# Experts in rising order of size behind five fixed ones, and four down loads requested after the first row gathers

## The edit

The 27 movable experts are ranked by rising count: nine places of two groups come first, then 17 of three, and the one of four last. The arithmetic of `cap` (rows of a place) and `base` (its first row) follows; it has one VectorE instruction more. The down weights of places 0 to 3 are requested behind the wait for the first two row gathers, and not ahead of it.

```diff
-GROUPS = [r for r, n in enumerate([3] * NW + [4] + [3] * 17 + [2] * 9) for _ in range(n)]
+GROUPS = [r for r, n in enumerate([3] * NW + [2] * 9 + [3] * 17 + [4]) for _ in range(n)]
...
-    tie = [65536 * (NW - e) if e < NW else NE - 1 - e for e in range(NE)]
+    tie = [65536 * (e - NW) if e < NW else e for e in range(NE)]
...
+                for p in range(2):
+                    sp.wait_ge(xb_full[p], 16)
                 for e in range(4):
                     load_dn(e, e)
-                for p in range(2):
-                    sp.wait_ge(xb_full[p], 16)
                 load_gu(4, 4)
                 sp.wait_ge(routed, 1)
                 load_dn(4, 4)
...
-                step(dve.tensor_tensor(beats, key.unsqueeze(1)..., key.unsqueeze(2)..., ALU.is_gt))
+                step(dve.tensor_tensor(beats, key.unsqueeze(1)..., key.unsqueeze(2)..., ALU.is_lt))
                 step(dve.tensor_reduce(place, beats, AX, ALU.add))
-                step.mark(dve.tensor_scalar(cap, place, float(NW), float(GRP), ALU.is_equal, ALU.mult))
-                step.mark(dve.tensor_scalar(jump, place, float(NW + 18), float(GRP), ALU.is_ge, ALU.mult))
-                step.mark(dve.tensor_scalar(base, place, float(NW), float(GRP), ALU.is_gt, ALU.mult))
-                step(dve.tensor_scalar(nov, place, -float(NW + 18), 0.0, ALU.add, ALU.max))
-                step.mark(dve.scalar_tensor_tensor(out=cap, in0=cap, scalar=float(3 * GRP), in1=jump, op0=ALU.add, op1=ALU.subtract))
-                step(dve.scalar_tensor_tensor(out=base, in0=place, scalar=float(3 * GRP), in1=base, op0=ALU.mult, op1=ALU.add))
-                step.mark(dve.scalar_tensor_tensor(out=base, in0=nov, scalar=-float(GRP), in1=base, op0=ALU.mult, op1=ALU.add))
+                step.mark(dve.tensor_scalar(cap, place, float(NE - 1), float(GRP), ALU.is_ge, ALU.mult))
+                step.mark(dve.tensor_scalar(jump, place, float(NW), float(GRP), ALU.is_ge, ALU.mult))
+                step.mark(dve.tensor_scalar(base, place, float(NW + 9), float(GRP), ALU.is_ge, ALU.mult))
+                step(dve.tensor_scalar(nov, place, -float(NW), 0.0, ALU.add, ALU.max))
+                step.mark(dve.scalar_tensor_tensor(out=cap, in0=cap, scalar=float(3 * GRP), in1=base, op0=ALU.add, op1=ALU.add))
+                step(dve.tensor_scalar(nov, nov, 9.0, -float(GRP), ALU.min, ALU.mult))
+                step.mark(dve.tensor_tensor(cap, cap, jump, ALU.subtract))
+                step(dve.scalar_tensor_tensor(out=base, in0=place, scalar=float(3 * GRP), in1=nov, op0=ALU.mult, op1=ALU.add))
```

More of the change, by code:

```diff
@@ L2418, in _ @@
                 step(dve.scalar_tensor_tensor(out=key, in0=counts, scalar=float(NE), in1=con("tie"), op0=ALU.mult, op1=ALU.add))
-                step(dve.tensor_tensor(beats, key.unsqueeze(1).broadcast_to([P, NE, NE]), key.unsqueeze(2).broadcast_to([P, NE, NE]), ALU.is_gt))
+                step(dve.tensor_tensor(beats, key.unsqueeze(1).broadcast_to([P, NE, NE]), key.unsqueeze(2).broadcast_to([P, NE, NE]), ALU.is_lt))
                 step(dve.tensor_reduce(place, beats, AX, ALU.add))
-                step.mark(dve.tensor_scalar(cap, place, float(NW), float(GRP), ALU.is_equal, ALU.mult))
-                step.mark(dve.tensor_scalar(jump, place, float(NW + 18), float(GRP), ALU.is_ge, ALU.mult))
-                step.mark(dve.tensor_scalar(base, place, float(NW), float(GRP), ALU.is_gt, ALU.mult))
-                step(dve.tensor_scalar(nov, place, -float(NW + 18), 0.0, ALU.add, ALU.max))
-                step.mark(dve.scalar_tensor_tensor(out=cap, in0=cap, scalar=float(3 * GRP), in1=jump, op0=ALU.add, op1=ALU.subtract))
-                step(dve.scalar_tensor_tensor(out=base, in0=place, scalar=float(3 * GRP), in1=base, op0=ALU.mult, op1=ALU.add))
-                step.mark(dve.scalar_tensor_tensor(out=base, in0=nov, scalar=-float(GRP), in1=base, op0=ALU.mult, op1=ALU.add))
+                step.mark(dve.tensor_scalar(cap, place, float(NE - 1), float(GRP), ALU.is_ge, ALU.mult))
[6 more added lines that the diff above has]
+                step(dve.scalar_tensor_tensor(out=base, in0=place, scalar=float(3 * GRP), in1=nov, op0=ALU.mult, op1=ALU.add))
                 step(dve.tensor_tensor(excess, counts, cap, ALU.subtract))
```

## The program it belongs to

```python
def hier_moe(h, ...):                       # cut to the core
    ...                                     # top_i: two experts of the chosen group, gates: their weights
    def expert_block(args):
        xb, e = args
        hid = jax.nn.silu(xb @ w_eg[e]) * (xb @ w_eu[e])
        return hid @ w_ed[e]
    ...
    y = jnp.einsum('nkd,nk->nd', y_slot, gates)
```

## Baseline

| what | value |
|---|---|
| median of 3 runs | 2698.16 us (2690.39 to 2700.79) |
| profiled execution | 2689.56 us, its span 2687.7 us |
| PE busy | 2392.2 us, 89% of the span |
| DVE / ACT / POOL busy | 1149.1 / 709.4 / 369.5 us |
| chain that ended last | PE 71%, DVE 11%, issue 5%, PEld 4%, ACT 4%, DMA 2% |
| gate/up weights, us to landing | 52 + 12 loads of 2048 KB, 14.2 and 13.5 |
| down weights, us to landing | 64 loads of 1024 KB, 12.2 |
| moved by DMA | 386.19 MB, mean 144 GB/s |

### Profiler output for the unedited kernel

The page is one execution under the profiler, slowest core; times in us unless marked ns, Lnnn a source line. Parts: engine busy times, 40 slices in busy tenths (PEclk is TensorE's granted clock), DMA queues, the critical chain, the costliest instruction groups (busy, mean ns, idle before and its releaser), DMA issues.

```text
span 2687.7 us, 37671 instructions
## 1 busy us (share of the span) xinstructions
PE 2392.2 (89%) x15472; PEld 1395.9 (52%) x15472; DVE 1149.1 (43%) x2152; ACT 709.4 (26%) x1452; POOL 369.5 (14%) x523
## 2 busy tenths in 40 slices
PE   7999997899999968998599999888999999599964
PEld 4644555666666643333365455555566675333323
DVE  3245556743232353332351555575422332633325
ACT  2123444432111331111401244533311032211113
POOL 0003323310000001111100132161100000011111
PEclk9999998899999979999799999988989999699997
DMA  5001001152232148999510100013521311799965
GB/s 173 18 18 28 12 5 36 41 200 82 92 136 87 63 190 312 412 423 405 221 35 4 33 18 6 4 37 122 196 71 40 136 71 63 279 369 415 422 280 193
DMA packets 80715, 386.19 MB, mean 144 GB/s; under 512 B 20638, under 2 KB 27420, under 8 KB 61276
## 3 DMA queue, kind: packets, MB, share of 16 engines
q1 hardware_dynamic: 62380, 304.92, 29.6%
q0 software_dynamic: 17568, 76.57, 7.4%
q10 hardware_dynamic: 576, 2.10, 0.2%
HBM read 352.42 MB, written 40.36 MB: 146 GB/s over the span
## 4 chain that ended last, share of the span: by engine, by line
PE 71%; DVE 11%; issue 5%; PEld 4%; ACT 4%; DMA 2%; POOL 1%; PEldq 1%; POOLq 0%; SPq 0%; DVEq 0%; ACTq 0%
PE ps L707 13%; PE ps L1363 12%; PE ps L1387 6%; PE ps L1277 4%; PE ps L765 4%; PE ps L845 4%; PEld ps L707 4%; PE ps L857 2%; PE ps L873 2%; PE ps L1043 2%; PE ps L823 2%; PE ps L1349 2%; PE ps L976 1%; DVE nmax L1954 1%; DVE arena L2053 1%
## 5 line engine op out<-in xcount | busy, mean ns | idle before, releaser
L707 PE MATMUL ps<-arena,ring 128*128 128x352 f32 x1704 | 509.7, 462 | 1.9 <-ACTq L459 1.0
L707 PEld LDWEIGHTS ps<-arena,ring 128*128 128x128 f32 x1704 | 325.6, 191 | 183.7 <-issue 5.0
L1363 PE MATMUL ps<-arena 128*32 128x512 f32 x2304 | 322.5, 614 | 25.6 <-issue 19.9
L2496 DVE COPY arena<-ps 128x1024 f32<-128x1024 f32 x44 | 53.9, 1224 | 342.6 <-PE ps L1349 342.6
L1363 PEld LDWEIGHTS ps<-arena 128*32 128x32 f32 x2304 | 93.3, 113 | 195.2 <-issue 195.2
L1387 PE MATMUL ps<-arena 128*32 128x512 f32 x1408 | 160.2, 595 | 3.8 <-ACT arena L1765 3.8
L845 PE MATMUL ps<-arena 96*128 96x512 f32 (+3 forms) x384 | 146.1, 490 | 0.0
L2635 POOL DMA_INDIRECT arena<-xrow,arena x46 | 47.2, 1026 | 600.8 <-DVE arena L2471 322.1
L1535 ACT ACTIVATE ring<-ps 128x512 f32<-128x512 f32 (+2 forms) x192 | 87.1, 490 | 123.8 <-PE ps L857 123.8
L1277 PE MATMUL ps<-arena,ring 128*128 128x352 f32 x384 | 117.7, 463 | 1.6 <-DVE arena L2329 1.6
L1043 PE MATMUL ps<-consts,arena 128*128 128x128 f32 x640 | 99.4, 295 | 19.4 <-ACT arena L1650 10.4
(11 more groups left out here) (436 smaller groups left out, 3620.7 us busy)
## 6 DMA issues: line engine op xcount, KB each, us to landing
arena<-in_w_gu SPq DMA_DIRECT2D x52, 2048.0 KB, 14.2
arena<-in_w_dn SPq DMA_DIRECT2D x64, 1024.0 KB, 12.2
ring<-in_ring SPq DMA_DIRECT2D x56, 512.0 KB, 3.6
ring<-in_w_gu SPq DMA_DIRECT2D x12, 2048.0 KB, 13.5
arena<-yrow SPq DMA_DIRECT2D x16, 1024.0 KB, 7.6
arena<-in_mem_k SPq DMA_DIRECT2D x16, 512.0 KB, 7.1
arena<-in_mem_v SPq DMA_DIRECT2D x16, 512.0 KB, 10.1
xrow<-arena SPq DMA_DIRECT2D x16, 512.0 KB, 7.8
```

Source lines behind the costliest of these rows:

```text
L707: mm = pe.matmul(ps[:, (j % 2) * NCH + c, 0:CH], ring[:, j // per, (j % per) * units + k, :], src[:, k, tok], start=k == k0, stop=k == uni ...
L1363: mm = pe.matmul(ps[r, 2 + n % 2, :], xb_t[:, n % 2, k, r], w_gu[e % NW][:, k, :], start=k == 0, stop=k == KT - 1, skip_group_check=True)
L2496: dve.tensor_copy(xb_t[:, n % 2, :, :], xt_ps).then_inc(tx_evac, 1)
```

## Expected

Full transfers at 425 GB/s were taken to bound the expert stage, its bytes unchanged; earlier freed slots give 2 us a layer, smaller terms cancelling or 0.2 us, so 4 us in two layers: 2694 us, between 2679 and 2711.

## Timing with the edit

The edit cost 0.72% of the run time.

| what | before | with the change |
|---|---|---|
| median | 2697.05 us (2689.9 to 2700.79, 9 runs) | 2715.08 us (2705.7 to 2722.8, 9 runs) |
| ratio, 95% interval | 1 | 1.0072 [1.0055, 1.009] |
| profiled execution, span | 2689.56, 2687.7 us | 2715.08, 2713.2 us |
| expert stage, layer 1 / layer 2 | 280.5 / 280.1 us | 287.5 / 286.8 us |
| TensorE's waits for gate/up weights in it | 9.45 / 10.4 us | 15.9 / 15.9 us |

The change made the kernel slower by 0.7%, 18 us. Blocks are counted from 0 to 21.

What follows compares the result with a forecast made beforehand.

Steps and rivals of the forecast that it cites:

- Where the stage is bound: Expert stage of each layer: transfers run full at 425 GB/s, TensorE never waits except near the end, at two-group experts.
- Small experts stop TensorE early in the rising order: Expert stage: a small expert asks 8.7 us of transfers against 5.8 us of TensorE; stops around seventh to ninth block.
- The last weights land when the bytes are through, as before: End of the expert stage: rising order takes no byte away, so only transfer time lost at the start can be won.
- three-group experts win no lead back: Expert stage behind the small experts: a three-group expert asks 9.3 us of transfers against 8.8 us of TensorE.
- The gain at the start: 1020 to 1040 us, transfers at 254 GB/s, some 8 us lost: four delayed down loads (10 us) fill it, starting nothing sooner.
- The 2 us a layer: Expert stage, after the down loads fill the start: earlier freed slots give about 2 us of transfers a layer.
- The rival with 2713 us: Expert stage: TensorE stops before many blocks, 1.9 us of low clock each; four unhidden a layer give 2713 us; slower 0.14.

## Looking back

### Why the prediction was wrong

The prediction said 2694 us, between 2679 and 2711 us, with 2 us won in each layer. Measured were 2715.08 us, with 6.8 us lost in each expert stage (the time from the first block's transposes to the last down matmuls, once a layer). A block is four groups of 32 rows; the nine small experts have two groups, most others three, one four.

**Where the stage is bound: right for the kernel before.** The prediction took the transfers as full at 425 GB/s and TensorE as nearly full beside them, with stops only at the small experts. The trace agrees: 425 GB/s in 1140 to 1160 us with TensorE busy all the time. The Trainium skill, "DMA: Bandwidth & Descriptors", section "Bandwidth", has the same 425 GB/s for a single core's load of 16 MB.

**Small experts stop TensorE early in the rising order: right.** It put the stops around the seventh to ninth block, counted from one; they came ahead of the sixth, seventh, eighth and tenth, the largest of 6.4 us.

**The failed step: "The last weights land when the bytes are through, as before".** From this the prediction concluded that the end of the stage stays where it was, and that stops at the front are paid with time that the transfers need anyway. In the rising order the end is TensorE's. It had stopped 15.4 and 15.3 us in the two layers by the tenth block, against 9.45 and 10.4 us in the whole stage before, and from there to the last block there was one wait for weights in each layer, of 0.50 and 0.61 us, while the transfers ran out ahead of it (0.10 busy in 1280 to 1300 us). With 9.4 MB of gate/up weights fewer in the last nine experts the stage stayed at 286.5 us; with 9.4 MB fewer in the nine small ones in front it fell to 276.5 and 278.2 us. The time of all bytes together is a lower bound; which bytes are needed first decides.

**Main cause of the outcome.** The rising order lengthens TensorE's waits for gate/up weights from 9.9 to 15.9 us a layer, and with them the expert stage from 280.3 to 287.1 us in the mean of the two layers: 13.7 us of the 18 us between the medians. The order alone does it: with the down loads put back ahead of the gathers the stages were still 286.3 and 286.1 us and the kernel was slower by a ratio of 1.0091 [1.0061, 1.0121], while the later down loads alone gave 1.0001 [0.9984, 1.0018]. That the two together make 0.9 us a layer more than the order alone is within what single profiles differ by.

**Why a stop in front costs more than one at the end.** The prediction said that three-group experts win no lead back. That holds, in both directions. Rows counted as they move, 17.3 MB for a stage of 22 blocks, such an expert needs 3.7 MB, 8.8 us at 425 GB/s, against 8.8 us of TensorE. In the kernel before, a gate/up load requested at 1052 us took 12.6 us to land and one requested at 1204 us took 18.1: the transfers fall slowly behind even there. Nothing shows on TensorE, since the weights go to a ring of five slots, and five experts of three groups are 44 us of work. In the run of small experts the five slots are 29 us, each small expert needs some 2.5 us more of transfers (3.54 MB, 8.3 us) than of TensorE (5.84 us), and the queue's lag comes through. These are estimates from the bytes and times of the traces. At the end of the stage that lag is cut off with the last block. Anywhere else, blocks follow that must wait for it. The trace of the kernel after shows the worst of them, block 9, whose last group alone needs a further expert; its weights were requested at 1127.01 us, and the timeline of the queue and then of TensorE reads:

```profile
1125.82 0.33 SPq L615 DMA_DIRECT2D arena<-in_w_dn  x1
1127.01 0.33 SPq L612 DMA_DIRECT2D arena<-in_w_gu  x1
```

```profile
1143.67 1.94 PE L1363 MATMUL ps<-arena 128*32 128x512 f32 x8 [6.42 <-issue]
```

The slot had been free since the gate/up matmuls of block 7 ended at 1120.75 us. The request came 6 us later because the sync engine makes its requests in the order of the program, and a down load stood ahead of this one and waited for the down matmuls of block 6, which ended at 1125.57 us. The transfers were full meanwhile (420 GB/s in 1120 to 1140 us), so the bytes bound this stop at least in part; what the order of the requests costs was not tried.

The runs bear this out for the position: small experts in front 287.1 us, in the middle 287.2, at the end but ahead of the largest 283.8, at the very end 280.3. Whether five or thirteen experts of three groups stand ahead of them makes no difference; with nothing but one block behind them half of the loss goes. Each figure is the mean of the two stages of one profile. The last 3.5 us, between small experts late and small experts last, belong to the largest expert behind them instead of ahead, or to the rising order among the 17; no run parts these two. Only 1.5 of them are waits for weights; in the first layer the gate/up matmuls that ran slow took 1.4 us more in sum. By the numbers above the largest one is the only expert with more work than transfers, 11.7 us against some 9, which helps only while there is something left to load.

**The gain at the start: right, and worth nothing.** The delayed down loads filled the idle transfer time (426 GB/s instead of 254 in 1020 to 1040 us), as the prediction had said, and started nothing sooner. The 2 us a layer that the prediction still added for slots freed earlier didn't appear.

**The rival with 2713 us came near in number and is wrong in what costs.** It was right that TensorE would stop before four blocks a layer, but it charged the loss to 1.9 us of low clock behind each. Gate/up blocks behind a stop did take 9.70, 8.93 and 7.07 us instead of 6.87, but so they did before (three at 8.8 us). Taking the waits out of both stages leaves 271.0 and 269.6 us before and 271.5 and 270.9 us after, so clock and everything else make 0.9 us a layer and the waits 6.0. That a wait for a DMA lets TensorE's clock fall and the next matmuls run slow is also what the Trainium skill says, "TensorE: Matmul & The Clock Gate", section "Loop structure matters more than you think"; this case agrees for the stop of 6.42 us (8.93 us behind it, granted clock 0.83 in 1140 to 1160 us). A stop of 2.11 us cost 0.2 us behind it, and before the change one of 2.35 us cost 1.9 us, so the length of a stop alone did not tell its price here.

**What stays open.** 4 us of the 18 lie outside the expert stages. In the two profiles that part differs by 11.8 us, with clock 1.00 before and 0.95 after in 1600 to 1700 us, in unchanged code, but it also moved by 7.6 us in the run with only the later down loads, whose median was that of the kernel before. All kernels in the rising order, and those with the small experts moved, were somewhat slower than their stages explain: with the order alone, 23 us against 12. In the traces this goes with the clock. Outside the two stages TensorE was at the lower of its two levels for 228 and 234 us in the two profiles of the falling order, which took 2127.2 and 2134.8 us there, and for 240 to 253 us in the six others, which took 2136.1 to 2142.4 us. Why it was, and whether the order of the experts has a part in it, was not settled.

### What to carry to other kernels

Where a stage has transfers and matmuls in near balance, compare running sums and not totals: for every block, the bytes that must have landed by then against the work done by then, with the largest shortfall being the time lost. Work that is short for its bytes belongs at the very end, where its lag is cut off (280.3 us against 287.1 in front). That work which is long for its bytes should come ahead of it is argued here and not shown by itself. And count the depth of a prefetch ring in time: five slots were 44 us of three-group experts and 29 us of small ones, while a gate/up load of the kernel before took 8.3 to 25.9 us to land in the first stage.

### What the runs showed of the hardware

- A gather or scatter of a block moved only its real rows. The transfers of the software queue in the stage were 17.3 MB, which is 2112 rows of 4 KB, twice; 22 full blocks of 128 rows would have been 23.1 MB. The prediction had charged full blocks.
- TensorE's granted clock differs from one execution of a kernel to the next: over nine executions of the kernel after, its mean was 0.937 to 0.945, and the execution with the lowest took 2722.8 us, the one with the highest 2705.7 us. So a difference of a few us between single profiles says little where the code is the same.
